# Swapping two PSUM banks between the products of a Mamba-2 scan: the state's product and the step's outputs

## What was changed

In the second scan (`n` from 16) the two banks are swapped: the state's product goes to bank 7, which nothing else of these steps uses, and the outputs go to bank 4, which they share with the turned rows. So `state(n)` waits for the state update of the step before (it needed the copies L1893 and L1411 of step `n + 1`), `out(n)` waits for those copies (it needed L1444 of step `n - 1`), and `front(n + 2)` waits for L1444 of step `n` (it needed L1436 of step `n`). The first scan is as before, and no instruction is added or taken out.

```diff
         def state(n):
             pe.wait_ge(*D.at("ssd", n, "xdtE"))
-            b = take((4,), ("psn", n), (D, ("ssd", n, "hT")))
+            b = take((4,) if n < 16 else (7,), ("psn", n), (D, ("ssd", n, "hT")))
             e.matmul(bank(b), xsbm[n % 2][:, 512:640], xdtE[n % 2][:, :], start=True, stop=True).then_inc(*P.mark("ssd", n, "psn"))
 
         def out(n):
             g, i = n // 16, n % 16
             t0 = i * 128
-            b = take((7,), ("yT", n), (D, ("ssd", n, "gated")))
+            b = take((7,) if n < 16 else (4,), ("yT", n), (D, ("ssd", n, "gated")))
             pe.wait_ge(*D.at("ssd", n, "cTe"))
             pe.wait_ge(*A.at("ssd", n, "hTb"))
```

## The computation

```python
def ssd_scan(x, dt, a, bm, cm, h0):
    ...
    cb = jnp.einsum('bclgn,bcsgn->bclsg', cm, bm)
    y_diag = jnp.einsum('bclsg,bclsgk,bcsgkp->bclgkp', cb, decay, xdt)
    to_end = jnp.exp(acum[:, :, -1:] - acum)
    chunk_states = jnp.einsum('bclgn,bclgk,bclgkp->bcgkpn', bm, to_end, xdt)
    ...
    def step(h, inp):
        s_c, d_c = inp
        return h * d_c[..., None, None] + s_c, h
    ...
    y_off = jnp.einsum('bclgn,bcgkpn,bclgk->bclgkp', cm, h_prev, jnp.exp(acum))
    y = (y_diag + y_off).reshape(bsz, t, SSM_HEADS, SSM_HEAD_DIM)
    return y, h_final.reshape(bsz, SSM_HEADS, SSM_HEAD_DIM, SSM_STATE)

def mamba2_branch(...):
    ...
    y = y + d_skip.astype(f32)[:, None] * xs.astype(f32)
    y = y.reshape(bsz, t, SSM_WIDTH) * jax.nn.silu(z.astype(f32))
```

## The kernel as it stood

| | before |
|---|---|
| median of 3 runs (lowest to highest) | 1069.69 us (1068.87 to 1073.63) |
| the profiled execution: its time, span of its slowest core | 1075.87 us, 1074.3 us |
| busy in that span: TensorE, VectorE, ScalarE | 936.6, 568.6, 531.8 us |
| the second scan's main part, 365 to 600 us (235 us): TensorE, VectorE, ScalarE busy | 192.47, 130.74, 142.82 us |
| granted TensorE clock there, and from 600 to 660 us | 0.85, 0.98 |

### One profiled run, no edit

How to read it: one execution, slowest core, us unless ns; L and a number is a source line. 1 busy time by engine, 2 the same in 40 slices (tenths; PEclk the granted TensorE clock), 3 DMA queues, 4 the chain that set the end, 5 groups by cost and what they waited for, 6 DMA issues and landing times.

```text
span 1074.3 us, 18711 instructions; the slowest of 8 cores (1047.8 to 1074.3 us)
## 1 busy us (share of the span) xinstructions
PE 936.6 (87%) x6696; PEld 489.6 (46%) x6696; DVE 568.6 (53%) x968; ACT 531.8 (49%) x876; POOL 148.9 (14%) x177
## 2 busy tenths in 40 slices
PE   2779898989998698988876999699998799898997
PEld 1334445456554254444443444355555244454543
DVE  3688995346664464445558577154336243342342
ACT  3567776355766665655666523445554032322221
POOL 2200001001002000000000023211012023323300
PEclk9899999989998699997978799999999899898999
DMA  9951108229411100303010102965354979989932
GB/s 203 197 76 60 50 1 99 32 36 162 60 21 20 20 1 2 39 1 40 1 20 1 41 21 49 124 93 80 59 95 85 223 172 240 235 203 224 238 125 68
DMA packets 99671, 94.52 MB, mean 88 GB/s; under 512 B 6002, under 2 KB 80018, under 8 KB 99580
## 3 DMA queue, kind: packets, MB, share of 16 engines
q0 software_dynamic: 52928, 43.10, 30.0%
q1 hardware_dynamic: 46652, 50.22, 15.6%
HBM read 116.16 MB, written 20.24 MB: 127 GB/s over the span
## 4 chain that ended last, share of the span: by engine, by line
PE 59%; DMA 15%; ACT 9%; DVE 8%; issue 7%; POOL 1%; SPq 1%; DVEq 0%; ACTq 0%; POOLq 0%
PE pp L727 26%; PE pp L1096 9%; PE pp L994 4%; DMA o_ssm_s<-ar 3%; DMA ring<-w_in 3%; DMA hn<-w_out 3%; DMA ar<-ck 2%; ACT ar L1947 2%; PE pp L853 2%; DMA ar<-st_ssm 2%; PE pp L865 1%; DMA o_ssm_s<-hn 1%; PE pp L849 1%; PE pp L919 1%; PE pp L831 1%
## 5 line engine op out<-in xcount | busy, mean ns | idle before, releaser
L727 PE MATMUL pp<-hn,ring 128*128 128x512 bf16 (+1 forms) x1760 | 360.7, 358 | 21.6 <-ACT mix L1824 7.8
L727 PEld LDWEIGHTS pp<-hn,ring 128*128 128x128 bf16 x1760 | 153.3, 100 | 191.5 <-issue 43.2
L1294 DVE SCALAR_TENSOR_TENSOR mix<-pp,ar,mix 128x509 f32<-128x509 f32 (+1 forms) x144 | 97.8, 738 | 22.4 <-ACT mix L1768 21.9
L1096 PE MATMUL pp<-hn,mix 128*128 128x512 bf16 (+1 forms) x420 | 96.2, 381 | 0.0
L579 POOL TENSOR_TENSOR ar<-ar 128x1 f32<-128x1 f32 (+1 forms) x53 | 37.4, 706 | 384.3 <-DVE ar L1632 145.6
L1625 DVE TENSOR_TENSOR ar<-pp,ar 128x512 f32<-128x512 f32 (+1 forms) x34 | 23.2, 690 | 115.8 <-PE pp L1096 109.0
L1096 PE MATMUL pp<-ring,mix 128*128 128x512 bf16 (+1 forms) x300 | 74.8, 399 | 0.8 <-DVE ar L1625 0.8
L572 POOL DMA_DIRECT2D ring<-w_in x27 | 23.9, 889 | 307.0 <-PE pp L727 273.0
L1096 PEld LDWEIGHTS pp<-hn,mix 128*128 128x128 bf16 (+1 forms) x420 | 41.6, 99 | 50.0 <-issue 1.4
L994 PE MATMUL pp<-ring,hn 128*128 128x512 bf16 (+1 forms) x272 | 60.9, 383 | 0.5 <-ACT mix L1969 0.5
L1768 ACT ACTIVATE mix<-pp,ar 128x509 f32<-128x509 f32 (+1 forms) x48 | 37.4, 780 | 39.8 <-PE pp L727 39.5
(11 more groups left out here) (306 smaller groups left out, 1653.0 us busy)
## 6 DMA issues: line engine op xcount, KB each, us to landing
ring<-w_in POOLq DMA_DIRECT2D x27, 512.0 KB, 11.6
ar<-x_p SPq DMA_DIRECT2D x20, 512.0 KB, 8.8
ar<-ck POOLq DMA_DIRECT2D x16, 512.0 KB, 5.6
ar<-cv POOLq DMA_DIRECT2D x16, 512.0 KB, 8.9
y_p<-ar SPq DMA_DIRECT2D x16, 512.0 KB, 6.4
ar<-st_ssm SPq DMA_DIRECT2D x27, 256.0 KB, 7.6
o_ssm_s<-ar SPq DMA_DIRECT2D x27, 256.0 KB, 8.1
mix<-x_p SPq DMA_DIRECT2D x12, 512.0 KB, 7.5
```

The costliest lines, as they stand in the source:

```text
L727: ins = e.matmul(bank(b)[:, 0:n], w[:, k, (c % 2) * 128:(c % 2) * 128 + 128], hnT[:, k, lo:lo + n], start=k == 0, stop=k == 7)
L1096: ins = e.matmul(bank(b)[:L], mixT[:, k, i * 128:i * 128 + L], wout(k)[:, half * 512:(half + 1) * 512], start=k == 0, stop=k == 23)
L1294: e.scalar_tensor_tensor(to, row[:, 0:509 + kk] if q == 0 else row[:, kk:kk + 509], cwc[:, c, 1 + kk:2 + kk], to, ALU.mult, ALU.add).then_ ...
```

## Forecast, written ahead of the run

The prediction took TensorE, in program order, to bound the second scan, with short waits on the other engines. Its sum was 4.4 - 3.0 = 1.4 us longer, giving 1071 us, range 1065 to 1077.

## Timing with the edit

Change in run time: +0.56%.

| | before | after |
|---|---|---|
| median of 8 runs, us | 1073.14 | 1076.12 |
| after / before | | 1.0056, 95% interval 1.0029 to 1.0083 |
| the profiled execution, us | 1075.87 | 1075.81 |
| mean span of the eight cores in it, us | 1061.3 | 1064.8 |

The change made the kernel slower by 0.56%, about 6 us; I had forecast 1.4 us. The medians count every execution; the ratios, and the means over several executions further down, leave out the slow ones, in which one die ran at a lower granted clock. The slowest core of the two profiled executions happens to have the same span (1074.3 us, core 5 before and core 4 after), so pages of slowest cores don't show the difference; stages of all eight cores do, further down.

The account below looks back on a forecast made before the run.

Parts of the forecast that it names:

- 5.3 us of idle time in front of step 18: `front(18)`, right behind `out(16)`, would wait for L1444 of step 16 behind the norm's scaling: 5.3 us of TensorE idle.
- 4.4 us passed on to the projection: Of the front's 5.3 us idle, about 4.4 us pass on, since the projection at 354.24 already waits 0.99 us.
- the six waits: Second scan: the state product's six waits for VectorE's copy L1411, 8.9 us in all, go; only part is won.
- three of the six waits for the copy L1411: The waits at 529, 501 and 556 us, counted as the gain, together 3.0 us.
- 1.5 us at 529 us: State product's wait at 529 us: 1.5 of 1.97 us won, as the outputs would still wait for the copy.
- At 501 us: State product's wait for L1411 at 501 us: nearly all of 0.78 us won.
- the stretch near 569 us: Two longest waits, near 569 and 581 us: ScalarE and VectorE bind, so TensorE would wait at the attention product instead.
- the waits at 543 us: The fourth wait for L1411, of 0.5 us, only passes to the lift; no gain counted.
- at 556 us: A wait of the same kind as at 501 us, with about as much won.
- The prediction's way to a faster kernel: TensorE's clock, 0.85 there, stays up; all 8.9 us return against 4.4 lost: about 1065 us; chance of faster 0.14.
- The other fronts: Fronts at the later steps: L1444 ends just before the next front, and costs nothing.

## Afterwards

### Why the prediction was wrong: the loss at one step was sized too small, and one gain was counted that isn't there

**The main cause.** The kernel became 0.56% (0.29 to 0.83%) slower because TensorE stands idle 5.4 to 5.8 us (eight cores) in the second step of the second scan. After the swap the front of step 18 writes the bank that holds the outputs of step 16, and comes right behind them; it must wait until VectorE has read them (L1444), and VectorE first scales rows for the group norm (2.74 us, itself released late by ScalarE) and forms two products. With the swap at all steps but this one the kernel took 1069.53 us, against 1074.76 us for the whole swap on the same chip. With the whole swap and that gating moved ahead of the scaling, it took 1067.30 us, and the wait was 1.23 us. With the swap at this step alone it took 1077.63 us; the kernel before took 1072.26 us there.

**The wait itself was foreseen.** The prediction had 5.3 us of idle time in front of step 18, for this reason, and 4.4 us passed on to the projection behind it. The trace shows 5.74 us, and 4.34 us more between the outputs of step 16 and that projection (12.13 against 7.79 us). So the mechanism was right, and what failed are two sizes: the price of this wait, and where the six waits give a gain. The measured 1076.12 us lies inside the range I gave, 1065 to 1077, by luck: the range was wide, and the kernel before measured 1073.14 us, not the 1069.69 I started from; of the 6 us I had forecast 1.4.

**What it costs in the end was sized too small.** I took the 4.4 us as the whole price. The swap at this step alone cost 0.67% (0.40 to 0.93%), which is 7.2 us of 1072.26. The mean span of the eight cores says the same more sharply: 1067.8 us over six executions against 1059.5 over 23 of the kernel before, 8.3 us (about 7 to 9.7). The stage with the wait accounts for 3.6 us of it (27.5 against 23.9 us, mean of the cores).

In the one profiled execution of that kernel the steps from 17 to 31 took another 2.5 us more than before (227.3 against 224.8), though their instructions and banks are those of before; the granted clock there was lower, 0.90 against 0.92 from 500 to 545 us and 0.75 against 0.80 from 545 to 605 us (mean of the cores; the work lies some us later in these windows). That is not the scatter of one execution: the clock over the whole span, mean of the cores, was 0.941 to 0.9455 in all six, and 0.946 to 0.956 in the 23 of the kernel before. But that the wait causes it is not shown: the whole swap has the same wait, and its clock was 0.945 to 0.954. So 3.6 us is shown as direct, and the rest of the 7.2 us stays open. For the whole swap, too, the second scan's stages together show 1.8 and 2.0 us of the 6.0 and 5.5 us (one execution each); where the rest arises stays open.

**The gain is not shown to be there, and not where I put it.** The prediction summed 3.0 us from three of the six waits for the copy L1411. The swap at steps 17 to 31 alone gave 0.19% (0.39% gained to 0.01% lost), 2.0 us by the ratio; by the mean span of the cores it gave 0.2 us, less than the scatter (1059.3 us over ten executions against 1059.5). By the ratios the halves add up, 7.2 lost and 2.0 gained against 5.5 for the whole swap on the same chip; by the mean spans they do not (8.3 and 0.2 against 4.8), and the runs don't say why. The largest of the three terms, 1.5 us at 529 us, was wrong. In the kernel before, 14.20 us lie between the front there and the attention's product after it:

```profile
525.55 0.38 PE L813 MATMUL pp<-ar,mix 128*128 128x128 bf16 x4
...
539.75 0.60 PE L919 MATMUL pp<-ar,mix 128*128 128x512 bf16 x2
```

In the changed kernel it is again 14.20 (14.2 on seven of the eight cores of either kernel):

```profile
526.47 0.38 PE L813 MATMUL pp<-ar,mix 128*128 128x128 bf16 x4
...
528.20 0.38 PE L838 MATMUL pp<-ar 128*128 128x512 bf16 x1
528.84 0.38 PE L831 MATMUL pp<-ar 96*128 96x512 bf16 x1 [0.26 <-ACT ar L1895]
...
535.15 5.68 PE L727 MATMUL pp<-hn,ring 128*128 128x512 bf16 x32 [1.34 <-ACT ar L1954]
...
540.67 0.60 PE L919 MATMUL pp<-ar,mix 128*128 128x512 bf16 x2
```

This is TensorE's timeline in the changed kernel: the wait before the state's product (L838) is gone, and the projection waits 1.34 us instead, for ScalarE's copy of the turned weights (L1954). ScalarE's timeline, in the changed kernel and then in the kernel before, says why that copy is no earlier:

```profile
533.48 0.62 ACT L1905 CAST ar<-ar 128x512 bf16<-128x512 f32 x1 [2.48 <-DVE ar L1436]
534.00 1.01 ACT L1954 COPY ar<-pp 128x1024 bf16<-128x1024 bf16 x1
```

```profile
533.08 1.01 ACT L1954 COPY ar<-pp 128x1024 bf16<-128x1024 bf16 x1
```

In both it begins 7.53 us after the front.

ScalarE runs in order, and ahead of that copy it narrows the state, which needs VectorE's update L1436. VectorE is bound there by its own queue; the update begins 6.23 us after the front in both kernels (in the one before at 531.78), in the changed one here:

```profile
532.70 0.69 DVE L1436 TENSOR_TENSOR ar<-ar,pp 128x512 f32<-128x512 f32 x1 [0.17 <-DVE ar L1433]
```

So TensorE being early changes nothing. At 501 us, where I had counted nearly all of 0.78 us, the projection now waits 0.80 us for the same copy, and between the quickest cores of either kernel the way from the front of step 25 to that of step 26 fell by 0.3 us (18.74 to 18.46). The prediction had said this of the stretch near 569 us, and it holds there: between the fronts of steps 30 and 31 the mean of the cores was 12.1 us before and 12.5 after. The step that failed was to take 529 us, and in part 501 us, for places where ScalarE follows TensorE.

**Some gain came where I had counted none.** From step 27 to 31 the mean of the cores fell from 49.5 to 48.7 us, in the stretch that ScalarE and VectorE bind. It lies around the waits at 543 us, which I had let only pass to the lift, and at 556 us, for which I had counted about 0.8: from the front of step 28 to that of step 29 the mean fell from 9.5 to 8.9 us, and from there to the front of step 30 from 13.8 to 12.7. The granted clock was higher: from 500 to 545 us 0.92 before and 0.97 after, from 545 to 605 us 0.80 and 0.84; with the swap from step 17 on 0.97 and 0.84. That the shorter idle pieces raised it was not tested. At the lower level (1.2 GHz) the lift's matmuls start 0.43 us apart (501.69, 502.12 and 502.55 us in the kernel before), at the higher (2.4 GHz) 0.22 (529.64 and 529.85). The Trainium skill, page "TensorE: Matmul & The Clock Gate", section "Wait — 56ns, not 53.3ns?", gives 426.7 and 215.7 ns for 512 columns at the two clocks; the trace agrees. The prediction's way to a faster kernel, all 8.9 us back through the clock, was far too much: with the clock up at the later steps, and without the long wait, the kernel was 2.0 us faster by the ratio.

**The other fronts cost nothing, as foreseen.** Of the later fronts one more waits for its gating, by 0.45 us, and the attention's scores (L902) behind it wait for ScalarE anyway, 2.21 us after and 2.72 before.

The Trainium skill, page "PSUM — Partial Sum Buffer", section "PSUM bank collisions raise a hardware error", says that the hardware doesn't arbitrate or stall when two engines access the same bank and quadrant (32 partitions) at once, and that the program must guard this by semaphores. By that rule the wait can be moved or shortened but not left out; no run here shows a collision.

### What to carry to other kernels

When a PSUM bank gets another user, read for every step, the first ones above all, where the event that frees the bank stands in the reading engine's program, and not only how long that instruction takes: here a 0.69 us gating behind 2.74 us of unrelated scaling held TensorE 5.4 to 5.8 us, and moving it ahead turned a loss of 0.5% into a gain of 0.26%. A wait that is taken away is a gain only as far as the next instruction that needs another engine; follow that engine's queue back before counting it.

### What the runs showed of the hardware that I had not expected

One idle stretch went with a loss larger than its own length: with the swap at step 16 alone, 5.4 to 5.8 us of idle lengthened its stage by 3.6 us on the mean, but the kernel by 7.2 us (4.3 to 10.0). The granted clock of the whole span was lower in all six of its executions (0.941 to 0.9455, against 0.946 to 0.956 before), and in the profiled one it was lower about 200 us behind the wait (0.75 against 0.80). Whether the wait caused it was not tested, and the whole swap, with the same wait, doesn't show it.
